# Experts of a small MoE on split operands: gate and up as 512-column matmuls, down with its weights stationary

## The chip, the core and the metric

The kernel runs on one core of one Trainium2 chip. The metric is the device time of one launch in microseconds (us), the median over several runs. A core has a matrix engine (TensorE, PE in the profile), a vector engine (VectorE, DVE), a scalar engine (ScalarE, ACT), GpSimd (POOL), and a queue on SyncE (SP) from which this kernel issues its weight transfers. The engines run side by side and wait for each other by semaphores. Matrix results go to PSUM, everything else lies in SBUF; weights come from HBM by 16 DMA engines.

## The reference

The model has two layers of one kind and two of another, on 256 tokens of width 1024, in fp32. The change touches the mixture of experts in the first kind of layer:

```python
N_GROUPS = 4; EXPERTS_PER_GROUP = 8; D_EXPERT = 256      # D_MODEL = 1024, 256 tokens
...
for g in range(N_GROUPS):
    hg = jax.nn.silu(jnp.einsum('nd,edf->nef', xt, w_g[g])) * jnp.einsum('nd,edf->nef', xt, w_u[g])
    y = y + jnp.einsum('nef,efd->nd', hg * comb[:, g, :, None].astype(hg.dtype), w_d[g])
```

Each token goes to 2 of the 32 experts (`comb` is zero elsewhere). An expert has a gate and an up matrix (1024 x 256 each) and a down matrix (256 x 1024). Around it stand attention branches, two layer norms and, in the second kind of layer, an MLP of width 4096.

## The kernel before

A `Plan` lists all steps in one order; each engine's program walks the same list and does its part of each step. Thus the order of the list is the order of each engine's queue. The weights lie in HBM in the order in which they are used, as blocks of 128 partitions x up to 2048 fp32 (1.05 MB). `take` announces a block, `fetch` steps (SyncE) bring blocks into the next free buffer of a list: three ring buffers, and tiles of other stages that are idle (`PT`, `H`, `V0`, `V1`, `GT`, `YA`, `YB`, which are lent and recalled).

**Raw and split blocks.** Outside the experts, a block is split: ScalarE rounds it to a high half in `fp32r` (L2069, tile `WSh`), VectorE subtracts to get the low half (L1493, tile `WSl`), each in two halves of 1024 elements. TensorE then multiplies high by high, high by low and low by high; each of these matmuls takes one pass. There are three pairs of `WSh`/`WSl`. `ahead` has the next blocks split early, up to `limit` of them; raw blocks are left out. The blocks of the experts are raw (`is_raw`): TensorE reads them as plain fp32 from the buffer, and a plain matmul shows as two records in the trace.

**One expert.** The tokens of an expert, at most 64 (`CAP`), stand as columns of `XG` (feature-major; the gather of all slots precedes the experts). For expert `e`:

- `tokens_of` (ACT L2240): copy 1024 features x 64 tokens to `XE` (in tile `SC`); a register load (L2233) gives the place.
- `expert` c = 0, 1 (PE): eight calls each, tokens stationary (128x64), 256 columns of gate or up moving; gate goes to partitions 0 to 63, up to 64 to 127, so that two calls work side by side in the array.
- ACT L2249 copies the result to `SE`; `turn_h` (PE L1359) transposes it in two pieces; ACT L2245 makes the tanh, DVE L1961 and L1963 make silu(gate) times up, tile `HT` (in `TMP`).
- `down` (PE): four calls, `HT` stationary, 512 columns of the down matrix moving, two side by side; ACT L2266 copies to `YD`; `turn_y` (PE L1378) transposes it in four pieces; ACT L2277 writes it to `YC`.

`down` of expert `e - 1` stands between `expert` and `turn_h` of expert `e`. After the last one `keep_on` gives TensorE four filler matmuls; `turn_ys` (PE L1384) turns `YC`, ACT L2260 and DVE L1971 scale it, and `scatter` adds it up. VectorE has a few steps of other work between the experts (`weight`, `gated`, `embedded`: one an expert from expert 2 on), and the late part of the routing after expert 0. If an expert had more than 64 tokens, a branch (`overflow`) would compute the rest.

## Time and profile before

| | us |
|---|---|
| median of 3 runs | 1938.12 (1936.38 to 1939.8) |
| the profiled execution, its own time | 1939.8 |
| its span in the profile | 1937.6 |
| TensorE busy | 1829.8 (94%) |
| VectorE busy | 1032.1 (53%) |
| ScalarE busy | 864.7 (45%) |
| DMA read from HBM | 423.58 MB, 219 GB/s over the span |

The page cuts the span into 40 slices of 48.4 us; a digit is the busy share in tenths, and the last line what the DMA engines moved:

```profile
PE   7999999998899999998988999999999999999998
PEld 6789874444588898554447889989998889998997
DVE  5876841100478867211008666675446676675444
ACT  5454533333445544433325555354444654344442
DMA  7426179999454353899992533355554533444552
GB/s 284 154 96 239 60 289 421 420 421 421 184 198 150 124 220 120 357 420 421 421 412 101 196 131 116 126 194 177 193 179 171 191 119 124 147 178 174 193 180 84
```

The two runs of nines in the DMA line (slices 7 to 10 and 17 to 21) are the experts of the two layers. A busy digit of TensorE is the time in which some matmul is in the array; it doesn't tell how much of the array works. The chain that ended last names the waits, and how much of the span each kind has:

```profile
PE 67%; DMA 16%; DVE 12%; ACT 3%; issue 1%; POOL 1%; DVEq 0%; SPq 0%; ACTq 0%; POOLq 0%
```

### The profile page before, as it was taken

The page shows a single profiled execution, that of the slowest core. Times are in us where ns is not written, and L with a number is a line of the kernel's source. Part 1 is how long each engine was busy: PE and PEld are TensorE (multiplying, and loading weights), DVE is VectorE, ACT ScalarE, POOL GpSimd, SP SyncE. Part 2 cuts the span into 40 slices and gives each one's busy share as a digit, 9 for nine tenths or more (in the row PEclk, how much of TensorE's full clock was granted, in tenths as well). Part 3 has the DMA queues.
Part 4 walks back from the last instruction along what each step waited for, and adds up shares of the span by engine and source line. Part 5 has one row for each costly group of instructions (what it writes and reads, how often), then busy time and mean ns, then how long its engine had stood idle before and what let it go on. Part 6 is the DMA issues. An engine that isn't in the chain of part 4 may idle for free.

```text
span 1937.6 us, 29536 instructions
## 1 busy us (share of the span) xinstructions
PE 1829.8 (94%) x12240; PEld 1502.3 (78%) x12240; DVE 1032.1 (53%) x1915; ACT 864.7 (45%) x1502; POOL 70.5 (4%) x78
## 2 busy tenths in 40 slices
PE   7999999998899999998988999999999999999998
PEld 6789874444588898554447889989998889998997
DVE  5876841100478867211008666675446676675444
ACT  5454533333445544433325555354444654344442
POOL 2000000000000000000000000000101000000001
PEclk9999999999999999999998999999999999999999
DMA  7426179999454353899992533355554533444552
GB/s 284 154 96 239 60 289 421 420 421 421 184 198 150 124 220 120 357 420 421 421 412 101 196 131 116 126 194 177 193 179 171 191 119 124 147 178 174 193 180 84
DMA packets 61037, 426.63 MB, mean 220 GB/s; under 512 B 6960, under 2 KB 7088, under 8 KB 11872
## 3 DMA queue, kind: packets, MB, share of 16 engines
q1 hardware_dynamic: 59760, 421.65, 57.1%
q8 instruction: 100, 1.64, 0.3%
q0 software_dynamic: 416, 1.81, 0.3%
q10 hardware_dynamic: 720, 1.19, 0.2%
q14 instruction: 41, 0.34, 0.0%
HBM read 423.58 MB, written 1.05 MB: 219 GB/s over the span
## 4 chain that ended last, share of the span: by engine, by line
PE 67%; DMA 16%; DVE 12%; ACT 3%; issue 1%; POOL 1%; DVEq 0%; SPq 0%; ACTq 0%; POOLq 0%
PE bank L1124 53%; PE scp L1124 11%; DMA ring<-wts 7%; DMA H<-wts 5%; DVE WSl L1493 3%; DMA GT<-wts 2%; PE bank L1234 1%; DMA PT<-wts 1%; DMA V<-wts 1%; ACT WSh L2069 1%; DVE sm L1641 1%; ACT SC L2122 1%; PE bank L1261 1%; DVE scp L1639 1%; PE bank L1203 1%
## 5 line engine op out<-in xcount | busy, mean ns | idle before, releaser
L1493 DVE TENSOR_TENSOR WSl<-ring,WSh 128x1024 fp32r<-128x1024 f32 (+2 forms) x404 | 461.2, 1185 | 190.8 <-ACT WSh L2069 189.8
L2069 ACT CAST WSh<-ring 128x1024 fp32r<-128x1024 f32 (+2 forms) x404 | 391.4, 1022 | 172.7 <-PE scp L1124 88.0
L1124 PE MATMUL bank<-XTh,WSh 128*128 128x256 f32 x1216 | 348.1, 286 | 3.6 <-DVE GT L1761 2.5
L1124 PE MATMUL bank<-XTl,WSh 128*128 128x256 f32 x1216 | 344.5, 283 | 0.0
L1124 PE MATMUL bank<-XTh,WSl 128*128 128x256 f32 x1216 | 344.5, 283 | 0.0
L1124 PEld LDWEIGHTS bank<-XTh,WSh 128*128 128x128 f32 x1216 | 233.6, 192 | 6.2 <-DVE WSl L1493 3.0
L1124 PEld LDWEIGHTS bank<-XTl,WSh 128*128 128x128 f32 x1216 | 233.6, 192 | 0.2
L1124 PEld LDWEIGHTS bank<-XTh,WSl 128*128 128x128 f32 x1216 | 233.5, 192 | 0.0
L1961 DVE SCALAR_TENSOR_TENSOR TMP<-TMP,bank 128x128 f32<-128x128 f32 x64 | 18.4, 288 | 393.4 <-ACT TMP L2245 393.4
L1124 PE MATMUL bank<-WSh,XTh 128*128 128x512 f32 (+4 forms) x544 | 202.2, 372 | 12.5 <-DVE WSl L1493 10.8
L1124 PE MATMUL bank<-WSh,XTl 128*128 128x512 f32 (+4 forms) x544 | 200.2, 368 | 0.0
L1124 PE MATMUL bank<-WSl,XTh 128*128 128x512 f32 (+4 forms) x544 | 200.0, 368 | 0.0
L1124 PE MATMUL scp<-WSh,FA 128*128 128x512 f32 x512 | 159.3, 389 | 0.0
L1124 PEld LDWEIGHTS bank<-WSh,XTh 128*128 128x128 f32 x544 | 103.8, 191 | 28.2 <-DVE WSl L1493 11.1
L1124 PE MATMUL bank<-FA,WSh 128*128 128x256 f32 x640 | 116.4, 284 | 0.0
L1124 PEld LDWEIGHTS bank<-WSh,XTl 128*128 128x128 f32 x544 | 103.8, 191 | 14.0
L1124 PEld LDWEIGHTS bank<-WSl,XTh 128*128 128x128 f32 x544 | 104.0, 191 | 13.4
L1124 PE MATMUL bank<-ring,SC 128*64 128x256 f32 x896 | 108.6, 385 | 6.0 <-ACT SC L2266 4.6
L1124 PEld LDWEIGHTS scp<-WSh,FA 128*128 128x128 f32 x512 | 96.1, 188 | 19.9
L2277 ACT COPY A<-bank 128x512 f32 (+1 forms) x64 | 37.7, 589 | 145.8 <-PE bank L1378 145.8
L1124 PEld LDWEIGHTS bank<-FA,WSh 128*128 128x128 f32 x640 | 99.7, 192 | 0.7 <-issue 0.7
L1124 PE MATMUL scp<-WSl,FA 128*128 128x512 f32 x256 | 99.7, 389 | 0.0
(301 smaller groups left out, 2635.5 us busy)
## 6 DMA issues: line engine op xcount, KB each, us to landing
ring<-wts SPq DMA_DIRECT2D x266, 1024.0 KB, 4.9
V<-wts SPq DMA_DIRECT2D x40, 1024.0 KB, 16.3
PT<-wts SPq DMA_DIRECT2D x30, 1024.0 KB, 12.8
H<-wts SPq DMA_DIRECT2D x26, 1024.0 KB, 12.9
GT<-wts SPq DMA_DIRECT2D x12, 1024.0 KB, 17.8
A<-wts SPq DMA_DIRECT2D x8, 1024.0 KB, 7.6
ring<-wts SPq DMA_DIRECT2D x8, 584.0 KB, 6.1
ring<-wts SPq DMA_DIRECT2D x4, 832.0 KB, 5.8
```

Of the source, the lines that this page charges most:

```text
L1124: return nc.tensor.matmul(dst, lhsT, rhs, start=start, stop=stop)
L1203: last = nc.tensor.transpose(bank[u % 4][0:s.w, j * P:(j + 1) * P], src, ident)
L1234: last = nc.tensor.transpose(bank[u % 4][:, j * P:(j + 1) * P], src(t, c), ident)
L1261: last = nc.tensor.transpose(bank[u % 4][:, (j - s.first) * P:(j - s.first + 1) * P], p_at(j // nk)[:, j % nk * P:(j % nk + 1) * P], ident)
L1493: nc.vector.tensor_tensor(lo[:, c], buf[:, c], hi[:, c].bitcast(F32), ALU.subtract).then_inc(*lo_done.inc(("block", i)))
L1639: nc.vector.tensor_tensor(v, v, mask.unsqueeze(1).broadcast_to([P, 4, kl - m0]), ALU.add).then_inc(*dve_done.inc())
L1641: nc.vector.tensor_reduce(mx[:, h], scp[:, h, 0:kl], AX.X, ALU.max).then_inc(*dve_done.inc())
L1961: nc.vector.scalar_tensor_tensor(h, h, 1.0, v[:, :, 0, :], ALU.add, ALU.mult).then_inc(*dve_done.inc())
L2069: nc.scalar.copy(hi[:, c], buffers[s.buffer][:, c]).then_inc(*hi_done.inc(("half", i, k)))
L2122: ins = nc.scalar.activation(SC[:, h, 0:kl], scp[:, h, 0:kl], ACT.Exp, bias=nb[t][:, h:h + 1], scale=SCALE[s.name], accum_out=zs[t][:, h:h ...
L2277: nc.scalar.copy(YC[:, :, bass.ds(first[s.e], CAP)].rearrange("p (h c) s -> p h c s", h=2), bank[u % 4][:, :].rearrange("p (c h s) -> p h ...
```

## The change

The gate and up blocks are now split like the others; only down blocks stay raw. `XE` (moved to tile `FA`) holds the tokens' high half in columns 0 to 63 and their low half in 64 to 127. VectorE makes the low half. One call per 128 features and weight half then has all 128 columns stationary and 512 columns (gate and up) moving, 16 calls an expert; the result is 128x512, rows 0 to 63 from the high tokens and 64 to 127 from the low ones. ScalarE copies 512 columns, TensorE transposes four pieces, VectorE folds the two row halves with a TENSOR_REDUCE into `GU`, and from there on it is as before. `down` turns the operands round: 128x128 pieces of the raw down matrix are stationary, the 64 columns of `HT` move, and the result comes out feature-major. So `turn_y` and `YD` go. In the plan, `limit` changes from 0 to 3 in the experts (1 for expert 0), `YA` and `YB` are recalled one expert earlier, and the place of `ys` and of the splits for the next stage moves ahead of the last `down`.

```diff
     def is_raw(spec):
-        return spec[0][0] in ("w_exp_gate", "w_exp_down")
+        return spec[0][0] == "w_exp_down"
...
-        self.limit = 0
         for e in range(NE):
-            if e == 2:
+            if e == 1:
                 self.recall("YA", "YB")
...
             for c in range(2):
+                self.limit = 3 if e else 1
                 i = self.take(*((name, (l, e // EPG, e % EPG), k, 1, 0, DE) for k in range(4 * c, 4 * c + 4)
                                 for name in ("w_exp_gate", "w_exp_up")))
                 self.add("expert", l=l, e=e, c=c, i=i, u=u)
                 self.release(i)
-                if c == 0 and e >= 2:
-                    self.add("turn_y", l=l, e=e - 2, u=self.bank("act"))
...
+            if e == NE - 1:
+                ys = len(self.split_block)
+                self.split_block.append(("ys", l))
+                self.limit = 2
...
-        self.add("turn_y", l=l, e=NE - 2, u=self.bank("act"))
+        self.pace = 1
         self.keep_on(4)
         self.down(l, NE - 1)
-        ys = len(self.split_block)
-        self.split_block.append(("ys", l))
-        self.pace = 1
         self.recall("PT", "GT", "V1")
-        self.limit = 2
-        self.ahead(len(self.specs) - 1, self.specs[-1])
-        self.add("turn_y", l=l, e=NE - 1, u=self.bank("act"))
...
-        XE = [SCF[:, i * 512:(i + 1) * 512].rearrange("p (k s) -> p k s", k=KD) for i in range(2)]
-        SE = [SCF[:, 1024 + i * 256:1280 + i * 256] for i in range(2)]
-        YD = SCF[:, 1536:2048]
+        XE = [FA[:, i * 1024:(i + 1) * 1024].rearrange("p (k s) -> p k s", k=KD) for i in range(2)]
+        SE = [SCF[:, 1024 + i * 512:1536 + i * 512] for i in range(2)]
+        GU = [TMP[:, 256 + i * 256:512 + i * 256].rearrange("p (g f s) -> p g f s", g=2, f=2) for i in range(2)]
...
                     for k in range(4):
-                        for g in range(2):
-                            last = mm(bank[u % 4][64 * g:64 * g + 64, 0:DE], XE[s.e % 2][:, 4 * s.c + k, :], w[:, k, g, :],
-                                      s.c + k == 0, s.c + k == 4)
+                        for h in range(2):
+                            last = mm(bank[u % 4][:, :], XE[s.e % 2][:, 4 * s.c + k, :], w[h][:, k, :], s.c + k + h == 0, s.c + k + h == 5)
...
-                    for f in range(2):
-                        for h in range(2):
-                            last = mm(bank[u % 4][64 * h:64 * h + 64, :], HT[s.e % 2][:, f, :], w[:, f, h, :], f == 0, f == 1)
+                    for m in range(KD):
+                        for f in range(2):
+                            last = mm(v[:, m, :], w[:, f, m * P:(m + 1) * P], HT[s.e % 2][:, f, :], f == 0, f == 1)
...
+                elif s.kind == "tokens_of":
+                    hi, lo = XE[s.e % 2][:, :, 0:CAP], XE[s.e % 2][:, :, CAP:2 * CAP]
+                    dve.wait_ge(dve_done, "offsets", l)
+                    first = e.value_load(offi[0:1, s.e:s.e + 1], min_val=0, max_val=SLOTS)
+                    dve.wait_ge(act_done, "tokens", l, s.e)
+                    nc.vector.tensor_tensor(lo, XG[:, :, bass.ds(first, CAP)], hi.bitcast(F32), ALU.subtract).then_inc(
+                        *dve_done.inc(("tokens", l, s.e)))
...
+                    dve.wait_ge(pe_done, "bank", u)
+                    nc.vector.tensor_reduce(v.rearrange("p g f s -> p (g f) s"), both, AX.X, ALU.add).then_inc(*dve_done.inc(("bank", u), ("folded", l, s.e)))
```

The order of the instructions changes as follows. On TensorE, one expert in the middle of the first layer before (`SC` holds tokens and `SE`, `TMP` the hidden units, `ring` and `PT` are weight buffers; the last two rows belong to the next expert):

```order
L1124 MATMUL bank<-ring,SC 64x256 [waits dve_done,landed_ring1]
L1124 MATMUL bank<-ring,SC 64x256 x7
L1378 MATMUL bank<-CST,SC 128x128 [waits act_done]
L1378 MATMUL bank<-CST,SC 128x128 x3
L1124 MATMUL bank<-ring,SC 64x256 [waits landed_ring2]
L1124 MATMUL bank<-ring,SC 64x256 x7
L1124 MATMUL bank<-ring,TMP 64x512 [waits dve_done,landed_ring0]
L1124 MATMUL bank<-ring,TMP 64x512 x3
L1359 MATMUL bank<-CST,SC 128x128 [waits act_done]
L1359 MATMUL bank<-CST,SC 128x128
```

And on TensorE after the change (`FA` holds the tokens; of the 16 rows of gate and up, the first two of each half stand here):

```order
L1120 MATMUL bank<-WSh,FA 128x512 [waits lo_done,dve_done]
L1120 MATMUL bank<-WSl,FA 128x512
...
L1120 MATMUL bank<-WSh,FA 128x512 [waits lo_done]
L1120 MATMUL bank<-WSl,FA 128x512
...
L1120 MATMUL bank<-TMP,ring 128x64 [waits dve_done,landed_ring0]
L1120 MATMUL bank<-TMP,ring 128x64 x15
L1353 MATMUL bank<-CST,SC 128x128 [waits act_done]
L1353 MATMUL bank<-CST,SC 128x128 x3
```

The first matmul of an expert waits for VectorE (`lo_done`, `dve_done`) and no more for a landing; the four transposes of the result have gone, and the four left are those of the hidden units.

On VectorE, one expert before, in the same place:

```order
L1961 SCALAR_TENSOR_TENSOR TMP<-TMP,bank 128x128 [waits act_done]
L1963 SCALAR_TENSOR_TENSOR TMP<-TMP,bank 128x128 [waits dve_done]
L1980 TENSOR_SCALAR O<-TMP,rt 128x512
```

And after the change (`offi` is the table of places, `A` holds `XG`):

```order
L1963 TENSOR_REDUCE TMP<-bank 128x256 [waits pe_done]
L1965 SCALAR_TENSOR_TENSOR TMP<-TMP 128x128 [waits act_done]
L1967 SCALAR_TENSOR_TENSOR TMP<-TMP 128x128 [waits dve_done]
L1983 TENSOR_SCALAR TMP<-TMP,rt 128x512
L1482 TENSOR_TENSOR WSl<-PT,WSh 128x1024 [waits hi_done] x2
L1482 TENSOR_TENSOR WSl<-V,WSh 128x1024 [waits pe_done,hi_done]
L1482 TENSOR_TENSOR WSl<-V,WSh 128x1024 [waits hi_done]
L1955 TENSOR_LOAD offi
L1955 ISA x2
L1957 ISA [waits act_done]
L1957 TENSOR_TENSOR FA<-A,FA 128x8x64
```

Between the small steps of one expert and the fold of the next, VectorE's queue now has four halves of low weights, the register load and the tokens' low half.

On ScalarE after the change, at the start of the experts (line 2079 makes the last gates, 2225 empties the gather):

```order
L2079 ACTIVATE V<-bank 128x352 [waits pe_done] x4
L2072 CAST WSh<-A 128x1024 [waits landed_YB]
L2072 CAST WSh<-A 128x1024
L2072 CAST WSh<-A 128x1024 [waits landed_YA]
L2072 CAST WSh<-A 128x1024
L2225 ACTIVATE A<-bank,PC 128x512 [waits pe_done] x4
L2232 CAST FA<-A 128x4x64 [waits act_done]
```

The four casts of expert 0 stand ahead of the first result of the gather; before, nothing stood between.

## Rows read from the trace of the kernel before

**Rows 1.** Windows: start:end, length, busy time per engine, PEclk, DMA share, GB/s.

```profile
270.00:275.00 5.00, 4.05 (x38) 2.35 (x36) 1.39 (x12) 1.17 (x3) 0.00 (x0) 1.00 0.02 5
...
420.00:470.00 50.00, 43.75 (x298) 21.75 (x296) 3.44 (x12) 15.78 (x34) 0.00 (x0) 1.00 1.01 421
```

**Rows 2.** Timeline of TensorE over one expert: start us, us, engine, line, op, count.

```profile
409.08 1.95 PE L1124 MATMUL bank<-GT,SC 128*64 128x256 f32 x16 [0.27 <-ACT SC L2266]
410.95 0.66 PE L1378 MATMUL bank<-CST,SC 128*128 128x128 f32 x4
411.54 1.95 PE L1124 MATMUL bank<-ring,SC 128*64 128x256 f32 x16
413.96 1.94 PE L1124 MATMUL bank<-ring,TMP 128*64 128x512 f32 x8 [0.47 <-DMA ring<-wts]
415.83 0.44 PE L1359 MATMUL bank<-CST,SC 128*128 128x128 f32 x2
416.55 1.95 PE L1124 MATMUL bank<-ring,SC 128*64 128x256 f32 x16 [0.28 <-ACT SC L2266]
```

**Rows 3.** Timeline: TensorE at experts 0, 2, 31 and after, both layers.

```profile
268.37 3.67 PE L1124 MATMUL bank<-A,SC 128*64 128x256 f32 x32
...
279.11 1.95 PE L1124 MATMUL bank<-PT,SC 128*64 128x256 f32 x16
...
492.55 1.95 PE L1124 MATMUL bank<-ring,SC 128*64 128x256 f32 x16 [0.46 <-ACT TMP L2245]
...
507.79 5.00 PE L1384 MATMUL bank<-CST,A 128*128 128x128 f32 x28 [2.15 <-ACT A L2277]
...
791.55 1.95 PE L1124 MATMUL bank<-PT,SC 128*64 128x256 f32 x16
...
1005.01 1.95 PE L1124 MATMUL bank<-ring,SC 128*64 128x256 f32 x16 [0.26 <-ACT SC L2266]
```

**Rows 4.** Timeline of TensorE: the gather, and an attention's weighted sum.

```profile
260.99 7.44 PE L1124 MATMUL bank<-OHT,FA 128*128 128x512 f32 x32
...
682.39 3.68 PE L1124 MATMUL bank<-V,PT 128*128 128x64 f32 x32
```

**Rows 5.** Two timeline rows; then groups by form (busy us, mean ns); a register load.

```profile
693.48 2.36 DVE L1493 TENSOR_TENSOR WSl<-ring,WSh 128x1024 fp32r<-128x1024 f32 x2 [3.24 <-ACT WSh L2069]
692.41 1.99 ACT L2069 CAST WSh<-ring 128x1024 fp32r<-128x1024 f32 x2
...
L1961 DVE SCALAR_TENSOR_TENSOR TMP<-TMP,bank 128x128 f32<-128x128 f32 x64 | 18.4, 288 | 393.4 <-ACT TMP L2245 393.4
L1765 DVE TENSOR_TENSOR H<-H,GT 128x512 f32<-128x512 f32 x24 | 16.6, 692 | 0.8
L1641 DVE TENSOR_REDUCE sm<-scp 128x4 f32<-128x512 f32 x16 | 11.1, 691 | 0.5
L2240 ACT COPY SC<-A 128x512 f32 x62 | 38.6, 622 | 16.1 <-issue 16.1
L2266 ACT COPY SC<-bank 128x512 f32<-128x512 f32 x64 | 37.5, 586 | 70.2 <-PE bank L1124 70.2
L2245 ACT ACTIVATE TMP<-bank 128x128 f32<-128x128 f32 x64 | 18.1, 283 | 2.7 <-PE bank L1359 2.7
L2233 ACTq TENSOR_LOAD <-offi x62: 272/278/293, 272.1 to 1002.0; - x62
```

**Rows 6.** Timeline of VectorE and ScalarE around the start of the experts.

```profile
257.67 0.75 DVE L1941 SCALAR_TENSOR_TENSOR OHT<-TMP,rt,OHT 128x512 fp32r<-128x512 f32 x1
260.27 0.46 ACT L2076 ACTIVATE V<-bank 128x352 f32<-128x352 f32 x1 [1.92 <-PE bank L1124]
262.12 3.50 ACT L2222 ACTIVATE A<-bank,PC 128x512 f32<-128x512 f32 x4 [1.39 <-PE bank L1124]
...
274.11 0.22 DVE L1874 RECIPROCAL sm<-sm 128x1 f32<-128x1 f32 x2
...
276.71 0.16 DVE L1957 TENSOR_TENSOR rt<-rt 128x4 f32<-128x4 f32 x1
```

51 lines of the change are left out of this document (21 added, 30 removed).

## The prediction

> **What bounds the kernel now.** I read the page first, then the windows, the timeline of TensorE over one expert, and last the rows of single instructions. The page says that TensorE is busy for 94% of the span, which tempts one to price everything by TensorE. The windows correct this for the stage that the change touches. In 420 to 470 us, in the middle of the experts of the first layer, the DMA engines are busy all the time (share 1.01) and move 421 GB/s, while VectorE has 3.4 of 50 us to do and ScalarE 15.8 [rows 1]. The reader is to see in the timeline that one expert takes 416.55 - 409.08 = 7.47 us, and that TensorE waits for the landing of a block in it [rows 2]. Three blocks of 1.05 MB are 3.15 MB, which at 421 GB/s are 7.47 us. So an expert costs what its weights cost on the way in, and TensorE's own work fits below: 1.87 and 1.95 us for the halves of gate and up, 0.59 for the four transposes, 1.87 for down, 0.44 for the two transposes that follow, 6.7 in all. Expert 2 starts at 279.11 and expert 31 at 492.55, which is 213.4 us for 29 experts; in the second layer it is 791.55 to 1005.01, 213.5 again [rows 3].
>
> From this follows the question to ask: the bytes stay as they are, so nothing on the engines can make the stage much shorter, and it becomes longer as soon as one engine needs more than 7.47 us for an expert.
>
> **The change, engine by engine, for one expert.** *TensorE.* Gate and up become 16 matmuls of 512 columns on split operands, in place of 16 calls (two side by side) on plain fp32. Such split pieces stand in the gather: 32 in 7.44 us, 0.227 each with the tail taken off [rows 4]. 16 x 0.227 = 3.63 us, against 3.8: a gain of 0.2. The fold to hidden units is 4 transposes where it was 2; four cost 0.59 [rows 2]. The four transposes that turned the result (0.59) go away. Down becomes 16 calls of a 128x128 stationary block of weights with 64 moving columns, each in two passes. Precisely this shape stands in the attention, 32 passes in 3.68 us, 0.110 each without the tail [rows 4]: 32 x 0.110 = 3.52 us against 1.87. With 0.08 for the change of kind between them, TensorE needs 3.63 + 3.52 + 0.59 + 0.08 = 7.82 us. That alone is 0.35 above the DMA's 7.47.
>
> *VectorE.* It now makes the low half of both blocks: four halves of 1024 elements, which follow each other at 1.14 us (a pair lasts 2.36, one 1.22), 4.64 in all with the tail. It loads a register for the place of the expert's tokens (0.28 on ScalarE's queue; the row nearest to it, since VectorE has none in this stage), subtracts for the tokens' low half (a 512 element TENSOR_TENSOR, 0.69), and folds 512 elements from PSUM (TENSOR_REDUCE, 0.69); the two small steps of 0.29 stay [rows 5]. Busy: 4.56 + 0.69 + 0.69 + 0.6 = 6.5 us, below 7.8. But they stand in a ring. The fold waits for the transposes, ScalarE's tanh for the fold, ScalarE's casts stand behind the tanh in its queue, VectorE's halves follow the casts, the tokens' low half stands behind them in VectorE's queue, and the next expert's first matmul waits for it. Around the ring: 0.15 until TensorE's end is seen (an allowance), 0.69 fold, 0.04, 0.28 tanh, 1.06 for the first cast (a pair lasts 1.99), 4.64 the four halves, 0.28 load, 0.69 tokens, 0.04: 7.87 us, and 0.08 of TensorE's tail: 7.9 [rows 5].
>
> The Trainium skill (VectorE: DVE Perf Modes, section The DRAIN you can't avoid) says that a VectorE operation doesn't start before the pipe of the one ahead is empty. The row shows otherwise for this pair, 2.36 where two of 1.22 would be 2.44 without overlap [rows 5]. By the rule the four halves are 4.88 and the ring 8.1, the sum at the end some 15 us higher; by the row it stays at 7.9.
>
> *ScalarE.* Four casts (3.93), the copy of 512 columns from PSUM (0.59), the tokens (0.62), tanh, and the copy to the result (0.59), about 6.0 us; the separate copy for the turned result goes [rows 5]. Its casts come ahead of the copy from PSUM, which the transposes wait for. They end at about 5.1 after the expert's start and the copy at 5.7, while TensorE is in down until 7.2: hidden by 1.5 us. Without that cover, it would cost its excess over 7.2.
>
> *DMA.* A gate block now gives its buffer back after VectorE's second half, one expert ahead of its use. In the period e, its three releases come at about 4.4, 6.7 and 7.3 us, and the block fetched by the second is cast two experts later, some 10 us after its issue; 2.5 of them are the transfer. So the DMA keeps its 7.47 us of work inside 7.9, and costs nothing.
>
> So the two loops stand at 7.82 and 7.9, and I take 7.9 us an expert in place of 213.4 / 29 = 7.36 (the first of them ran below 7.47 on stock). 29 x 7.9 = 229.1. Beside them, fourteen experts carry one more step of VectorE of up to 0.69 us, which was in its idle time; half of a step falls into the wait for the first cast, I count 0.2 each, 2.8. The transposes and sums of the slot weights at expert 10 (8 transposes 1.16, 16 passes at 0.110 1.76) were hidden as well: 2.9. Together 234.8 against 213.4, **+21.4 us a layer**.
>
> **The start of the stage.** ScalarE ends its last piece of the gates at 260.73 and starts on the gather's results at 262.12 [rows 6]. The four casts for expert 0 now stand between: 260.73 + 3.93 = 264.7, so the gather is emptied 2.5 us later, the second half of the tokens is there at 272.2 and its low half at 272.7; VectorE (free at 258.4 [rows 6]) has its four halves by 266.4 and the two sums of X (four pieces of 1024 elements, 1.22 each) and the first tokens' low half by 271.7. The second half of expert 0 starts at 272.8. Then VectorE's queue is the path: expert 0 ends 274.6, copy and tokens of expert 1 276.3, tokens low 277.0, fold 277.7, tanh and small steps 278.7, the late routing (274.11 to 276.87, 2.8 us) [rows 6] 281.5, both blocks that the plan puts there at once 286.1, one more 288.4, load and tokens 289.4. Expert 2 starts at about 289.9 where it is 279.11 now: **+10.8 us a layer**. This is the softest term, since a queue that I put a step too late saves its length: 5 to 14.
>
> **The end of the stage.** From the start of expert 31 to the turning of the result it is 507.79 - 492.55 = 15.24 us now [rows 3]. Then it is 3.71 for the two halves, 3.52 down of 30, 0.59 transposes, 1.9 the filler matmuls (8 passes of 256 columns that have no neighbour, as long as 16 in pairs [rows 2]; they cover the fold, tanh and small steps, 1.7), 3.52 down of 31, 0.15, 0.59 the copy, 0.06: 14.0, **-1.2 us a layer**. The casts for the next stage, which ran ahead of that copy, fall under the longer down.
>
> **The sum.** 21.4 + 10.8 - 1.2 = 31.0 a layer, 62 for two. The profiled execution took 1939.8 us (span 1937.6 and 2.2 around it), which gives 1939.8 + 62 = 2001.8. The median of the runs is 1938.1, 1.7 lower; I say 2001.
>
> **Rivals.** *The ring is longer than its parts (chance 0.27).* VectorE, ScalarE and TensorE are coupled with nearly no slack (7.82 to 7.9), and each added wait of 0.1 or 0.2 us shows in full: a register load that isn't hidden, halves that start only with both casts (another 0.97). At 8.4 us an expert it is 58 x 0.5 = 29 more: 2030. For it speaks that ScalarE is idle for 0.26 us ahead of its tokens with nothing to wait for but the register load (16.1 us in 62) [rows 5]; against it that the same pair of splits runs without gaps elsewhere.
>
> *Only TensorE binds and the start is hidden (0.15).* If the register load and part of the ring overlap, the period is 7.75, and if the queues at the start run ahead, 5 us are lost there: 29 x 7.75 + 5.7 - 213.4 = 17.0, + 5 - 1.2 = 20.8 a layer, 1981.
>
> *The stage stays bound by the DMA and ends sooner (0.04), the other side.* Its place is the end of the stage: if both loops are under 7.47 us, the landing of the last block sets the end as now, and only the end term is left, 2 x -1.2, about 1936. It decides at 7.47. It needs the 64 column passes to cost under 0.100 and the ring to lose 0.4. The rows speak against both. Nor can the stream begin sooner: the DMA stands still at 270 to 275 us (share 0.02) as no buffer is free [rows 1], and the first release of a ring buffer comes at about 275.6 as now. No change at all needs the same and a start that costs what the end gives (0.03).
>
> TensorE is granted full speed (1.00, the 2.4 GHz level) in the window of the experts [rows 1], and pieces of the new width keep their 0.227 over the whole gather [rows 4], so I add nothing for the clock.
>
> **How the numbers follow.** The forecast with its own bounds (7.8 to 8.1 an expert, start 7 to 13) has 0.51 and gives 1989 to 2016. With the rivals at 2030 and 1981, and 2 in 10 left out on both sides, the range is 1980 to 2032. Faster or slower is told here from 0.2% on, 3.9 us: faster 0.04, the same 0.03, slower 0.93.
>
> **What would show it.** In the profile after: DMA share in the middle of the experts at about 0.95 instead of 1.01, VectorE busy for over 80% there, and 7.9 us from one expert's first matmul to the next one's. Down as 32 passes in about 3.7 us, gate and up 16 in 3.8. The first matmul of an expert waits for VectorE's tokens or for nothing, and no longer for the DMA. Expert 2 starts some 30 us after the gather starts. I am wrong where the DMA still stands at 1.01 (then the loops were too dear by my rows), or where ScalarE's copy from PSUM is what the transposes wait for (then the hidden copy was not hidden, and the period is longer).

## The result, and the profile after

The changed kernel takes 1983.34 us (median of 4 runs, 1980.64 to 1985.64), the kernel before 1937.89 in the same comparison: ratio 1.0236, interval 1.0218 to 1.0256. It is 45 us slower. The forecast of slower by well over 0.2% and the range (1980 to 2032) held, the range by 3 us: the bounds of the forecast's own mechanism (1989 to 2016) did not, and 1983 lies inside the range because a rival had been given room there. The single value, 2001, was 18 us too high, and two terms of the sum were off in opposite directions.

In the page of the changed kernel (busy time of each engine, then the chain that ended last by engine) VectorE is busy for 71% of the span, where it was 53%. The share of DMA in the chain has fallen from 16% to 1%, and TensorE's has risen from 67% to 81%:

```profile
PE 1903.1 (96%) x12624; PEld 1733.7 (87%) x12624; DVE 1411.2 (71%) x2301; ACT 1078.1 (54%) x1694; POOL 67.0 (3%) x78
...
PE 81%; DVE 14%; ACT 3%; issue 1%; DMA 1%; POOL 1%; DVEq 0%; ACTq 0%; SPq 0%; POOLq 0%
```

The windows (busy time per engine, then granted clock, DMA share, GB/s) of the middle of the experts, of the start of the stage in either layer, and of the time from the end of the first long wait to expert 2 in either layer:

```profile
420.00:470.00 50.00, 50.00 (x345) 45.67 (x345) 42.37 (x53) 36.73 (x54) 0.00 (x0) 1.00 1.01 421
256.00:300.00 44.00, 37.02 (x194) 30.71 (x193) 35.31 (x61) 29.41 (x41) 0.99 (x2) 0.92 0.73 280
790.00:840.00 50.00, 42.99 (x210) 36.34 (x208) 37.58 (x66) 30.83 (x43) 0.99 (x2) 0.86 0.73 274
281.31:289.48 8.17, 8.17 (x44) 7.40 (x45) 5.18 (x5) 1.37 (x4) 0.00 (x0) 0.69 0.83 302
816.21:827.22 11.01, 11.01 (x45) 10.24 (x45) 5.18 (x5) 1.68 (x4) 0.00 (x0) 0.50 0.84 283
```

Against [rows 1] TensorE has gone from 43.75 to 50.00 us of 50: it no longer waits in the middle of the stage. VectorE went from 3.44 to 42.37 (85%). The DMA engines still show 1.01 there, and the next view shows why this is no sign that they bind. The timeline of TensorE over one expert (start, us, engine, line, operation), as [rows 2] were for the kernel before:

```profile
422.36 0.61 PE L1353 MATMUL bank<-CST,SC 128*128 128x128 f32 x4
422.72 0.49 PE L1120 MATMUL bank<-WSh,FA 128*128 128x512 f32 x1
...
426.27 0.39 PE L1120 MATMUL bank<-WSl,FA 128*128 128x512 f32 x1
426.50 3.68 PE L1120 MATMUL bank<-TMP,H 128*128 128x64 f32 x32
430.01 0.61 PE L1353 MATMUL bank<-CST,SC 128*128 128x128 f32 x4
430.38 0.49 PE L1120 MATMUL bank<-WSh,FA 128*128 128x512 f32 x1
```

No row has an idle time with a releaser behind it. One expert takes 430.38 - 422.72 = 7.66 us: 3.78 for the 16 pieces of gate and up, 3.51 for the 32 passes of down, 0.37 for the four transposes. Three blocks of 1.05 MB in 7.65 us are 411 GB/s, 98% of the 421 that this window moves. So more comes in there than the experts use up, and buffers fill; in other windows of the stage the share is 0.97 to 0.99. The binding engine must be read from the waits, not from the DMA's share. VectorE in the same expert:

```profile
423.01 0.69 DVE L1963 TENSOR_REDUCE TMP<-bank 128x256 f32<-128x512 f32 x1 [0.39 <-PE bank L1353]
...
425.01 2.36 DVE L1482 TENSOR_TENSOR WSl<-ring,WSh 128x1024 fp32r<-128x1024 f32 x2 [0.32 <-ACT WSh L2072]
427.29 2.36 DVE L1482 TENSOR_TENSOR WSl<-GT,WSh 128x1024 fp32r<-128x1024 f32 x2
429.56 0.69 DVE L1957 TENSOR_TENSOR FA<-A,FA 128x512 fp32r<-128x512 f32 x1
430.66 0.69 DVE L1963 TENSOR_REDUCE TMP<-bank 128x256 f32<-128x512 f32 x1 [0.41 <-PE bank L1353]
```

The tokens' low half ends at 430.25, and the matmul that needs it starts at 430.38: VectorE is 0.13 us early. Its fold then waits 0.41 for TensorE. So TensorE leads and VectorE follows closely. Last the marks of the stage, as in [rows 3] (the row at 281.31 is the second half of expert 1 in the first layer, the one at 816.21 the same in the second); the bracket is the idle time ahead of the row, with what ended it:

```profile
274.76 0.50 PE L1120 MATMUL bank<-WSh,FA 128*128 128x512 f32 x1 [0.87 <-DVE FA L1957]
281.31 0.80 PE L1120 MATMUL bank<-WSh,FA 128*128 128x512 f32 x1 [4.44 <-DVE WSl L1482]
289.12 0.61 PE L1353 MATMUL bank<-CST,SC 128*128 128x128 f32 x4
...
514.56 0.49 PE L1120 MATMUL bank<-WSh,FA 128*128 128x512 f32 x1
...
816.21 0.80 PE L1120 MATMUL bank<-WSh,FA 128*128 128x512 f32 x1 [4.42 <-DVE WSl L1482]
826.51 1.06 PE L1353 MATMUL bank<-CST,SC 128*128 128x128 f32 x4
```

The second half of expert 1 waits 4.4 us for its low half, in both layers, and then the granted clock is at the 1.2 GHz level for a while: its mean is 0.69 from there to expert 2 in the first layer, and 0.50 in the second. In the window of the start it is 0.92, which is 0.16 x 44 = 7 us at half clock, and in the second layer 0.86, which is 0.28 x 50 = 14 us. Not all of that is work: the clock falls while TensorE still waits (0.77 over 279 to 280 us, 0.50 from there to the end of the wait). After the four transposes of expert 1 comes expert 2, at 289.48 and 827.22, which is 8.17 and 11.01 us after the end of the wait. The same work at full clock is 1.9 for eight pieces (half of 3.78), 3.51 for down and 0.37 for the transposes, 5.8 in all. So the half clock costs 2.4 and 5.2 us up to expert 2, and 0.85 more in expert 2 of the second layer, which takes 8.50 us.

The same distances, read from the timeline of TensorE in eight kernels of this study, which the experiments explain (us; the gather's first matmul to expert 2, expert 2 to expert 31, expert 31 to the turning of the results; first layer / second layer). Each ratio is to runs of the kernel before that were made beside it:

| kernel | gather to 2 | 2 to 31 | 31 to turning | time, ratio |
|---|---|---|---|---|
| before | 18.12 / 18.10 | 213.44 / 213.46 | 15.24 / 16.06 | 1937.9, 1 |
| changed | 29.92 / 32.78 | 225.08 / 227.28 | 14.29 / 14.29 | 1983.3, 1.0236 |
| old down | 28.26 / 27.49 | 218.16 / 218.19 | 13.34 / 14.03 | 1966.5, 1.0144 |
| new down alone | 20.01 / 19.96 | 221.47 / 221.46 | 13.63 / 13.62 | 1957.9, 1.0108 |
| limit of 2 | 26.07 / 25.89 | 225.17 / 225.16 | 14.29 / 14.28 | 1978.9, 1.0208 |
| limit of 2, late routing | 24.29 / 24.11 | 229.14 / 227.36 | 14.28 / 14.29 | 1979.9, 1.0211 |
| gather first | 31.44 / 32.49 | 225.06 / 226.09 | 14.29 / 14.28 | 1989.8, 1.0249 |
| old down, limit of 2 | 26.12 / 25.91 | 218.78 / 218.03 | 13.32 / 14.04 | 1963.9, 1.0133 |

For the changed kernel this is 11.8 + 11.6 - 0.95 = +22.5 us in the first layer and 14.7 + 13.8 - 1.8 = +26.7 in the second, 49.2 in all, where the two spans differ by 1984.7 - 1937.6 = 47.1. The stage therefore explains the whole loss. The remaining -2.1 lies in other stages.

### The profile page after: what moved, and what is told of

It reads as the page before. It is cut to its first block, busy times and chain, and to the rows that moved or that the text cites. A ratio compares the mean times of both kernels' runs of the same rounds, so it can differ in the third digit from the quotient of the medians.

```text
span 1984.7 us, 31251 instructions
## 1 busy us (share of the span) xinstructions
PE 1903.1 (96%) x12624; PEld 1733.7 (87%) x12624; DVE 1411.2 (71%) x2301; ACT 1078.1 (54%) x1694; POOL 67.0 (3%) x78
## 3 DMA queue, kind: packets, MB, share of 16 engines
HBM read 423.58 MB, written 1.05 MB: 214 GB/s over the span
## 4 chain that ended last, share of the span: by engine, by line
PE 81%; DVE 14%; ACT 3%; issue 1%; DMA 1%; POOL 1%; DVEq 0%; ACTq 0%; SPq 0%; POOLq 0%
PE bank L1120 66%; PE scp L1120 11%; DVE WSl L1482 4%; PE bank L1353 1%; PE bank L1230 1%; ACT WSh L2072 1%; DVE sm L1630 1%; ACT SC L2125 1%; PE bank L1257 1%; DVE scp L1628 1%; POOL sm L2317 1%; PE bank L1199 1%; DMA V<-wts 0%; DVE sm L1435 0%; DVE XTl L1735 0%
## 5 line engine op out<-in xcount | busy, mean ns | idle before, releaser
L1482 DVE TENSOR_TENSOR WSl<-ring,WSh 128x1024 fp32r<-128x1024 f32 (+2 forms) x516 | 594.7, 1197 | 189.3 <-ACT WSh L2072 188.2
L2072 ACT CAST WSh<-ring 128x1024 fp32r<-128x1024 f32 (+2 forms) x516 | 501.7, 1026 | 180.3 <-PE scp L1120 88.0
L1120 PE MATMUL bank<-WSh,FA 128*128 128x512 f32 (+1 forms) x848 | 304.6, 392 | 12.8 <-DVE WSl L1482 8.9
L1120 PE MATMUL bank<-WSl,FA 128*128 128x512 f32 (+1 forms) x680 | 264.3, 389 | 0.0
L1120 PE MATMUL bank<-WSh,XTh 128*128 128x512 f32 (+4 forms) x544 | 201.9, 371 | 12.8 <-DVE WSl L1482 11.1
L1120 PEld LDWEIGHTS bank<-WSh,FA 128*128 128x128 f32 x848 | 158.4, 190 | 46.7 <-DVE WSl L1482 9.7
L1120 PEld LDWEIGHTS bank<-WSl,FA 128*128 128x128 f32 x680 | 129.6, 191 | 24.2
L1120 PEld LDWEIGHTS bank<-WSh,XTh 128*128 128x128 f32 x544 | 103.4, 190 | 28.8 <-DVE WSl L1482 11.6
L1120 PEld LDWEIGHTS bank<-TMP,ring 128*128 128x128 f32 x832 | 101.1, 199 | 2.2
```

Source lines behind the costliest of these rows:

```text
L1120: return nc.tensor.matmul(dst, lhsT, rhs, start=start, stop=stop)
L1482: nc.vector.tensor_tensor(lo[:, c], buf[:, c], hi[:, c].bitcast(F32), ALU.subtract).then_inc(*lo_done.inc(("block", i)))
L2072: nc.scalar.copy(hi[:, c], buffers[s.buffer][:, c]).then_inc(*hi_done.inc(("half", i, k)))
```

## Experiments

**Which half of the change costs what: the old down, and the new down alone.** In the first, everything that belongs to down goes back (also the copy to `YD` and the four transposes, not shown here), and gate and up stay split:

```diff
...
-                    for m in range(KD):
-                        for f in range(2):
-                            last = mm(v[:, m, :], w[:, f, m * P:(m + 1) * P], HT[s.e % 2][:, f, :], f == 0, f == 1)
+                    for f in range(2):
+                        for h in range(2):
+                            last = mm(bank[u % 4][64 * h:64 * h + 64, :], HT[s.e % 2][:, f, :], w[:, f, h, :], f == 0, f == 1)
...
```

> The changed kernel with the old down: hidden units stationary, 512 columns of the down matrix moving, copy to YD and four transposes of the result. Gate and up stay on split operands. Theory (TensorE alone sets the 7.65 us of an expert in the changed kernel, VectorE's ring has 0.13 us to spare): TensorE needs 3.78 + 1.87 + 0.36 + 0.59 = 6.6 us, so the expert falls to the transfer of its blocks, 7.47 us, or to the ring at 7.2 to 7.5. From expert 2 to expert 31 216.6 us or a little more in place of 225.1 (8.5 less a layer), the end of the stage within 1 us of the changed kernel's: 1964 to 1968 us. Rival (VectorE's ring sets 7.65 by itself): the distance stays at 222 to 225 us, and the time at 1976 to 1983. In both the start of the stage stays as late as in the changed kernel (expert 2 some 30 us after the gather starts).

Measured: 1966.49 us, ratio 1.0144 (1.0127 to 1.0161). The distance from expert 2 to 31 is 218.2, nearer to the first theory (216.6) than to the rival (222 to 225). So VectorE's queue by itself needs less than 7.65 us an expert. Two windows, in the middle and where it still has steps of other work:

```profile
420.00:470.00 50.00, 44.40 (x208) 27.12 (x205) 42.37 (x54) 40.53 (x60) 0.00 (x0) 1.00 1.01 421
320.00:370.00 50.00, 47.27 (x234) 29.73 (x234) 46.23 (x60) 41.29 (x61) 0.00 (x0) 1.00 1.01 417
```

TensorE now has 5.6 and 2.7 us to spare of 50, and VectorE is busy for 46.2 in the second. Up to expert 18 of the first layer most experts are 7.27 to 7.37 us apart, many of them with one extra step of VectorE. That is what VectorE's queue needs, and below the transfer's 7.47 as long as the stock of blocks lasts. In the first layer it is 7.44 to 7.48 from expert 21 to 30, the transfer.

In the second, the kernel before gets the new down and what belongs to it, and nothing else:

```diff
...
-                    for f in range(2):
-                        for h in range(2):
-                            last = mm(bank[u % 4][64 * h:64 * h + 64, :], HT[s.e % 2][:, f, :], w[:, f, h, :], f == 0, f == 1)
+                    for m in range(KD):
+                        for f in range(2):
+                            last = mm(v[:, m, :], w[:, f, m * P:(m + 1) * P], HT[s.e % 2][:, f, :], f == 0, f == 1)
...
```

> The kernel before with only the new down (128x64 weight blocks stationary, 64 columns moving); gate and up stay raw, so VectorE has no splits of them. Theory (down alone costs TensorE 1.65 us more an expert, and saves the four transposes of the result): TensorE needs 3.82 + 3.52 + 0.2 to 0.44 = 7.6 to 7.8 us, above the transfer's 7.47. From expert 2 to expert 31 219 to 223 us in place of 213.4; the start of the stage within 2 us of before, as the queues of ScalarE and VectorE there are the old ones; sum +8 to +9 a layer, about 1955 us. Rival (the start of the stage is late because of down and not because of the splits): expert 2 comes some 10 us later here as well, and the time is 1970 or more.

Measured: 1957.88 us, ratio 1.0108 (1.0090 to 1.0125). The timeline of TensorE, one expert:

```profile
425.12 0.39 PE L1355 MATMUL bank<-CST,SC 128*128 128x128 f32 x2
425.44 1.95 PE L1120 MATMUL bank<-ring,SC 128*64 128x256 f32 x16
427.22 1.90 PE L1120 MATMUL bank<-PT,SC 128*64 128x256 f32 x16
429.04 3.79 PE L1120 MATMUL bank<-TMP,V 128*128 128x64 f32 x32
432.67 0.39 PE L1355 MATMUL bank<-CST,SC 128*128 128x128 f32 x2
```

432.67 - 425.12 = 7.55 us and no wait, which is the same in nearly every expert of both layers. VectorE is busy for 3.45 of 50 us here and the start grows only by 1.9 us. So the new down by itself lifts TensorE over the transfer's 7.47 (+8.0 us a layer between experts 2 and 31), and the late start belongs to the splits: with the old down it is +10.1 and +9.4. The two together are no sum: +4.7 by the splits alone, +8.0 by down alone, +11.6 with both, as whichever is the longest loop sets the pace.

**Where is VectorE's limit: one more step for it in each expert.** A TENSOR_TENSOR of 512 columns, whose result nothing reads, behind the small steps:

```diff
+                    nc.vector.tensor_tensor(SCF[:, 0:512], XG[:, 0, 0:SLOTS], XG[:, 1, 0:SLOTS], ALU.add).then_inc(*dve_done.inc())
```

> The changed kernel with one more step of VectorE in each expert, a TENSOR_TENSOR of 512 columns (0.69 us) behind silu(gate) times up, whose result nothing reads. Theory (TensorE sets the period, and the ring through VectorE has 0.13 us to spare, plus 0.3 us of its wait for ScalarE's casts): an expert lengthens by 0.2 to 0.5 us, the time by 12 to 31 us. Rival (the ring sets the period): by the whole 0.69 us, 62 times, 43 us. Rival (the ring is far from binding): no change within 4 us.

Measured: 1998.68 us, ratio 1.0309 (1.0292 to 1.0326), 15 us more than the changed kernel, the first theory's lower part. From expert 17 on an expert takes 7.70 instead of 7.65, but up to there, where VectorE has other steps, mostly 7.8 to 8.1. VectorE's timeline in the two parts, one row per step of interest:

```profile
336.93 0.68 DVE L1963 TENSOR_REDUCE TMP<-bank 128x256 f32<-128x512 f32 x1
338.52 0.68 DVE L1968 TENSOR_TENSOR SC<-A 128x512 f32<-128x512 f32 x1
339.13 0.68 DVE L1987 TENSOR_TENSOR O<-O,TMP 128x512 f32<-128x512 f32 x1
339.73 4.62 DVE L1482 TENSOR_TENSOR WSl<-ring,WSh 128x1024 fp32r<-128x1024 f32 x4
344.98 0.69 DVE L1963 TENSOR_REDUCE TMP<-bank 128x256 f32<-128x512 f32 x1
...
427.30 0.69 DVE L1963 TENSOR_REDUCE TMP<-bank 128x256 f32<-128x512 f32 x1 [0.22 <-PE bank L1353]
```

At 427.30 the fold still waits 0.22 for TensorE: the added 0.60 has eaten the 0.32 of the wait for ScalarE's casts and half of the 0.41 ahead of the fold. Where a step of other work comes on top of the added one (339.13), no wait for TensorE is left: from fold to fold it is 344.98 - 336.93 = 8.05 us, all of it VectorE's own queue and its wait for ScalarE's tanh. So VectorE's limit lies just beside TensorE's 7.65. The changed kernel stands at its edge, and is not yet over it.

**What a pass of down is made of: 32 columns instead of 64.** The kernel leaves out the other 32 columns of every result, so half of the result's tile holds what was there before.

```diff
-                            last = mm(v[:, m, :], w[:, f, m * P:(m + 1) * P], HT[s.e % 2][:, f, :], f == 0, f == 1)
+                            last = mm(v[:, m, 0:32], w[:, f, m * P:(m + 1) * P], HT[s.e % 2][:, f, 0:32], f == 0, f == 1)
```

> The changed kernel with 32 instead of 64 columns of hidden units moving in each pass of down, the 128x128 weight blocks as before; the other 32 columns of the result are left out. It asks what a pass of 0.110 us is made of. Theory (a pass is as long as the load of its 128x128 weights): down keeps its 32 passes in 3.5 us and the expert its 7.65 us, the time stays within 4 us of the changed kernel's 1983. Rival (a pass costs what its columns cost): 32 passes in about 1.8 us, the expert falls to VectorE's and the transfer's 7.3 to 7.5 us, 1964 to 1972 us.

Measured: 2027.12 us, ratio 1.0464 (1.0438 to 1.0490). Neither case named this time. TensorE's timeline, and its window in the middle of the stage:

```profile
432.70 3.65 PE L1120 MATMUL bank<-TMP,ring 128*128 128x32 f32 x32
436.19 0.64 PE L1353 MATMUL bank<-CST,SC 128*128 128x128 f32 x4
...
420.00:470.00 50.00, 50.00 (x309) 44.78 (x308) 39.09 (x48) 34.15 (x48) 0.00 (x0) 0.90 1.01 422
```

On the question asked the first theory held: half the columns, and the 32 passes still take 436.19 - 432.70 = 3.49 us (3.51 with 64). So a pass of 0.110 us is not made of its moving columns. That it is the load of its weights is what is left, though no run changed that load. The Trainium skill (TensorE: Matmul & The Clock Gate, section LDWEIGHTS (loading the stationary operand)) gives the load in ns as its columns divided by 1.2, which makes 107 ns an estimate for 128 columns. The trace agrees, with 0.110 us a pass at 64 moving columns and 0.109 at 32. But the granted clock fell to 0.90 in the same window, where it is 1.00 in the changed kernel. TensorE is shown busy for 50.00 of 50 us in both. The experts at full clock are still 7.6 to 7.8 us apart, but about every second one takes some 9.2 us. From expert 2 to 31 it is 20.3 and 17.6 us more, which is most of the 44 us. The two kernels differ only in how many columns move in down (and in what the left-out columns hold). So a stretch that the profile shows as busy throughout can still lose its clock.

**The start: the limit of 2 at expert 0.** The second half of expert 1 is split ahead of the late routing:

```diff
-                self.limit = 3 if e else 1
+                self.limit = 3 if e else 2
```

> The changed kernel with the limit of 2 instead of 1 at expert 0, so that the second half of gate and up of expert 1 is split ahead of the late routing. Theory (the start is late because VectorE's queue holds the splits of expert 1 behind the routing; the changed kernel's TensorE waits 4.44 us for them at 281.31 us and runs at half clock until about 288): expert 2 starts 2.5 to 4.5 us sooner in each layer, more if the stretch at half clock goes as well; 1974 to 1978 us. Rival (the casts ahead of the gather's results set the start, and the wait only moves): less than 1 us a layer, 1981 to 1984.

Measured: 1978.91 us, ratio 1.0208 (1.0191 to 1.0225), against 1.0236. The wait of 4.44 us in expert 1 is gone:

```profile
274.50 0.66 PE L1353 MATMUL bank<-CST,SC 128*128 128x128 f32 x4 [1.71 <-ACT SC L2250]
276.44 0.80 PE L1120 MATMUL bank<-WSh,FA 128*128 128x512 f32 x1 [1.28 <-DVE FA L1957]
...
256.00:300.00 44.00, 40.02 (x224) 33.72 (x223) 38.96 (x64) 32.36 (x45) 0.99 (x2) 0.96 0.81 311
790.00:840.00 50.00, 44.65 (x264) 38.04 (x263) 44.31 (x72) 36.96 (x52) 0.99 (x2) 1.00 0.82 318
```

Two waits ahead of it have grown instead, to 1.71 for ScalarE's copy and 1.28 for the tokens (0.68 and 0.87 in the changed kernel). The granted clock rises from 0.92 to 0.96 and from 0.86 to 1.00. Expert 2 comes 3.9 and 6.9 us sooner, the second figure being mostly the clock. The theory held for the place, and the time is 0.9 us above its range. The size is less clear: from the gather to the turning of the results the layers are 3.8 and 9.0 us shorter, the two spans differ by 1984.7 - 1976.5 = 8.2, and the medians by 4.4. Part of this is that the profiled execution of the changed kernel (span 1984.7, some 2 us around it) lies 3.5 above its median; the rest went in other stages (see what stays open).

**The same with the late routing one expert later.**

```diff
-            if e == 0:
+            if e == 1:
                 for n in ROUTE_LATE:
```

> The changed kernel with two moves at the start of the experts: the limit of 2 at expert 0 (second half of gate and up of expert 1 split early) and the late routing (2.6 us of small steps on VectorE) one expert later. Theory (the 4.44 us wait of TensorE in expert 1 comes from what stands ahead of those splits in VectorE's queue, and the stretches at half clock, 6.8 us in the first layer and 13.7 in the second, follow from the waits): against the limit alone (1978.9 us) the routing's 2.6 us leave the path of expert 1 in both layers, and come back at expert 2 only as far as its splits were late: 1973 to 1977 us, and no half clock between experts 0 and 2. Rival (work of the same sum only changes place in a full queue): 1977 to 1981 us, as with the limit alone.

Measured: 1979.86 us, ratio 1.0211 (1.0195 to 1.0228), no better than the limit alone: the rival held. Expert 2 does come 1.8 us sooner, but between experts 2 and 31 there are 4.0 and 2.2 us more. In the first layer a stretch at half clock is part of this: expert 3 takes 9.24 us where it is 7.68 in the second. What is taken out of the full queue at one place is given back at the next.

**Casts ahead of the gather's results.** One block instead of two is split before the gather:

```diff
-        self.limit = 2
+        self.limit = 1
         self.ahead(len(self.specs) - 1, self.specs[-1])
```

> The changed kernel with one block instead of two split ahead of the gather, so that two casts of ScalarE (1.95 us) and two halves on VectorE (2.3 us) go from ahead of the gather's results to behind them. Theory (the start of the stage is one full queue on VectorE, from the first splits to the second half of expert 1): it gains nothing, since the halves only change place and the second half of expert 0 now waits for them: expert 2 starts at the same distance from the gather's start as in the changed kernel (29.9 us) or up to 4 us later; 1983 to 1991 us. Rival (as the prediction's first step had it, the casts ahead of the gather's results cost 2.5 us at the start): expert 2 comes 1 to 2.5 us sooner a layer, 1978 to 1981 us.

Measured: 1989.82 us, ratio 1.0249 (1.0232 to 1.0266). Expert 2 starts 31.44 and 32.49 after the gather instead of 29.92 and 32.78. The gather now runs through, but VectorE's halves are late for the second half of expert 0:

```profile
272.09 0.47 PE L1120 MATMUL bank<-WSh,FA 128*128 128x512 f32 x1 [3.49 <-DVE WSl L1482]
```

Within its range the theory held, and the rival, the prediction's own step, did not: taking 1.95 us of casts from ahead of the results saves nothing. Over the whole stage the two layers cancel (+1.5 and -1.5 us), so the 6.5 us more in the time lie elsewhere and are not explained by this edit.

**Both mends, old down and the limit of 2.** The edits are those shown above.

> Both mends of the changed kernel at once: the old down (1966.5 us alone) and the limit of 2 at expert 0 (1978.9 us alone). Theory (steady part and start are separate terms, the first set by TensorE's sum, the second by VectorE's queue): expert 2 starts 3 to 4 us sooner a layer than with the old down alone, 24.5 us after the gather's start, and 218 us lie between expert 2 and 31: 1959 to 1962 us. Rival (with the old down TensorE has room, so that a sooner start only lets it wait for blocks later): the distance from expert 2 to 31 grows by what the start gains, 1965 to 1967 us. In both it stays above the kernel before, 1939 us.

Measured: 1963.92 us, ratio 1.0133 (1.0116 to 1.0150), between the two cases. Expert 2 starts at 26.1 and 25.9, not at 24.5, for a wait now stands ahead of expert 2 itself (first layer):

```profile
287.62 0.80 PE L1125 MATMUL bank<-WSh,FA 128*128 128x512 f32 x1 [3.06 <-DVE FA L1967]
```

The steady part keeps its 218 to 219, so the rival's mechanism failed. Even so mended, the split operands stay 25 us behind the kernel before: the start is 8 us a layer later, and some 5 us more lie between experts 2 and 31.

**The end of the stage in the kernel before.** Three places for the same splits of the next stage's blocks. They stand ahead of the last `turn_y` in the kernel before, whose TensorE waits 2.15 us for ScalarE's copy there [rows 3]. First, behind that `turn_y`:

```diff
-        self.ahead(len(self.specs) - 1, self.specs[-1])
         self.add("turn_y", l=l, e=NE - 1, u=self.bank("act"))
+        self.ahead(len(self.specs) - 1, self.specs[-1])
```

> The kernel before with the splits for the next stage behind the last turning of the result, no more ahead of it. In the kernel before, ScalarE's four casts (2.42 us) stand ahead of its last copy to YC, and TensorE waits 2.15 us for this copy. Theory: the wait falls to 0.77 us in the first layer, and by up to 2 us in the second, where the casts are wider: 1.4 + 2.2 = 3.6 us, about 1935.6 us, ratio 0.998. Rival (the casts are then late for the matmuls that follow, which wait for the next stage's blocks): no change, ratio 1.000.

Measured: 1940.86 us, ratio 1.0010 (1.0001 to 1.0019). The theory's 1935.6 did not come. The stretch from expert 31 to the turning fell to 13.87 and 13.83, just as it had it, but a new wait of 2.10 us for VectorE follows (3.35 in the second layer), whose splits now come ahead of its scaling:

```profile
504.13 1.97 PE L1384 MATMUL bank<-CST,A 128*128 128x128 f32 x16 [0.77 <-ACT A L2277]
508.19 2.63 PE L1384 MATMUL bank<-CST,A 128*128 128x128 f32 x16 [2.10 <-DVE WSl L1971]
```

Counted from expert 31, TensorE reaches the first turned result of the second layer norm (L1234) 0.5 us sooner in the first layer (32.06 for 32.61) and 0.5 later in the second (34.49 for 34.00). So nothing is gained.

Second, the change's own place for them, ahead of the last but one down:

```diff
+            if e == NE - 1:
+                ys = len(self.split_block)
+                self.split_block.append(("ys", l))
+                self.limit = 2
             if e:
                 self.down(l, e - 1)
...
-        ys = len(self.split_block)
-        self.split_block.append(("ys", l))
...
-        self.limit = 2
-        self.ahead(len(self.specs) - 1, self.specs[-1])
```

> The kernel before with the one part of the change that touches the end of the stage alone: the splits for the next stage are placed ahead of the last but one down (in the kernel before: behind the last one). Theory (the distance from expert 31 to the turning of the results shrinks by 1.0 in the changed kernel and by 1.9 with the old down, because ScalarE's casts leave the path): -1.4 to -1.9 us a layer, about 1935 us, ratio 0.998. Rival (the blocks land too late for this place, as this kernel's stage is bound by its transfers, and the casts now hold up the copies of experts 30 and 31): 0 to +4 us a layer, 1939 to 1947 us, ratio 1.000 to 1.004.

Measured: 1948.78 us, ratio 1.0046 (1.0032 to 1.0060), even worse than the rival's upper end. ScalarE's timeline shows the blocks landing late, and the copy of expert 30 behind the casts:

```profile
499.54 1.26 ACT L2069 CAST WSh<-V 128x584 fp32r<-128x584 f32 x2 [3.93 <-DMA V<-wts]
502.12 0.58 ACT L2266 COPY SC<-bank 128x512 f32<-128x512 f32 x1
```

The end grows from 15.24 to 20.28 us, and in the second layer from 16.06 to 22.04. In the changed kernel this place is harmless, with 14.29 us in both layers, as its stage is not bound by transfers. Third, behind the scaling, under the scatter's matmuls:

```diff
-        self.limit = 2
-        self.ahead(len(self.specs) - 1, self.specs[-1])
         self.add("turn_y", l=l, e=NE - 1, u=self.bank("act"))
         for n in range(2):
             for j in range(4):
                 self.add("turn_ys", l=l, n=n, j=j, u=self.bank("dve"), m=ys)
+        self.limit = 2
+        self.ahead(len(self.specs) - 1, self.specs[-1])
```

> The kernel before with the splits for the next stage behind the scaling of the results (turn_ys), under the scatter's matmuls. With the splits directly behind the last turning, TensorE's wait for ScalarE fell from 2.15 to 0.77 us, and a wait of 2.10 us for VectorE came in its place, as VectorE's splits now stood ahead of its scaling; net 1.0 us a layer in the trace, and nothing in the time. Theory (here neither ScalarE nor VectorE has splits ahead of what TensorE waits for, and both stand idle under the scatter): the second layer norm starts 2.8 to 4 us sooner a layer, 1932 to 1936 us, ratio 0.996 to 0.9985. Rival (what is gained here is given back in stretches at half clock or in the following wait): 1937 to 1941 us, ratio 0.999 to 1.001.

Measured: 1936.31 us, ratio 0.9991 (0.9982 to 1.0000). Both waits are down, to 0.77 and 0.25 us, yet VectorE's splits now stand ahead of its sums for the next layer norm, whose first turned result waits 5.37 us for VectorE, where it was 4.20:

```profile
523.94 3.65 PE L1234 MATMUL bank<-CST,H 128*128 128x128 f32 x16 [5.37 <-DVE H L1827]
```

The first turned result comes 1.3 and 1.6 us sooner after expert 31, where the theory had 2.8 to 4. This is the fastest kernel here, by 1.8 us (1938.13 beside it), which is about what can be told from nothing. The time lies between the two cases; the ratio and the mechanism, a gain given back in the following wait, are the rival's.

## Why the prediction was right, and where it was off

**What binds.** That the stage grows once one engine needs more than 7.47 us for an expert is what decided. It is shown by the new down alone: TensorE's sum at 7.55, TensorE never waiting, and 8.0 us more between experts 2 and 31. The other half, that lighter engines do not bring an expert below the time of its transfers, shows with the old down, which falls back to 7.44 to 7.48 once its stock is used up. Of the signs named, these came: VectorE over 80% busy (85%), down in 3.5 us, gate and up in 3.8, expert 2 some 30 us after the gather, no wait for the DMA at an expert's start. One did not: the DMA's share was still 1.01 in that window. By the prediction's own words this would have made it wrong, in that the loops were too dear by its rows; so they were, by 0.25 us an expert, but not below the transfer. The sign could not tell these two apart, as 7.65 us an expert asks for 98% of the rate while buffers fill.

**The period of an expert: the mechanism right, the size too dear.** Predicted 7.9, measured 7.65. Of TensorE's sum, 3.63 + 0.08 for gate and up was 3.78, and 3.52 for down was 3.51. Only the four transposes failed: 0.59 read from [rows 2], 0.37 measured. The row was of transposes between two groups of matmuls of another kind; that its price included what surrounds it is likely, but no run shows it. With 0.37 the sum would have been 7.60. The ring through VectorE, 7.9, was the step that set the forecast, and it was wrong by more. From the fold's start to the tokens' end it is 7.24 us, where the terms gave 7.72. The register load (0.28 in the sum) is hidden, as VectorE does tokens directly behind the last half: 427.29 + 2.36 to 429.56 leaves no gap. The wait for ScalarE's first cast is 0.97 from the end of tanh instead of 1.06. Also the closing was wrong in kind: the tokens' low half lets the next expert's first matmul go, but the next fold waits for transposes that stand ahead of that matmul. Only 7.2 us are VectorE's own loop, and the fold waits about 0.4 for TensorE in a steady expert, so TensorE's 7.65 and not the ring sets the pace. In the Trainium skill (VectorE: DVE Perf Modes, section The DRAIN you can't avoid) "the next op does not start until the 8-stage pipe empties", though one that is not held starts earlier. The pairs lasted 2.36 here as in [rows 5], where two of 1.22 one after the other would be 2.44, so the measurement decides for a small overlap.

**The extras.** Fourteen experts with one more step were priced at 2.8 us a layer; their periods are 7.63 to 7.77, and 225.08 less 29 x 7.655 and the slot weights' 2.6 leaves 0.5 us for all of them. The slot weights were priced at 2.9 and cost 10.24 - 7.65 = 2.6. So the whole term between experts 2 and 31 was 21.4 a layer, and 11.6 and 13.8 were measured. This one term was 2 x 21.4 - 25.4 = 17.4 us too dear over both layers, which is the error of the forecast; what the start cost more (4.9) is about what other stages (-2.1) and the profiled execution's place above the median (3.5) give back. The 2.2 us more of the second layer are the 0.85 of half clock in expert 2 and 1.3 in one expert of 8.95 us: a cast of ScalarE waited 1.06 us there for the landing of its block (at 948.41), and TensorE then 0.91 for the tokens. So the transfers, which the prediction priced at nothing, do show once at 98% of their rate.

**The start.** Predicted +10.8, measured +11.8 and +14.7. The total looks right in the first layer, but that is in part luck, as it is made differently. Without the clock (2.4 and 5.2 us up to expert 2) 9.4 and 9.5 are left, so the queue was priced 1.3 us too dear. The clock, which the prediction put at nothing on the strength of the steady window, was missed: 3.8 us a layer on average. The step with the casts ahead of the gather's results (2.5 us) is not borne out: TensorE waits 0.37 us in the gather for them, and to move half of them gains nothing. No run moved all four. The step with the late splits behind the routing is shown: the limit of 2 takes the 4.44 us wait away.

**The end.** Predicted -1.2, measured -0.95 and -1.8, from the same cause (ScalarE's casts off the path). It holds, though the experiment with this place in the kernel before shows that it is harmful in a stage bound by transfers, which the prediction didn't say.

**The rivals.** The rival in which only TensorE binds, at 1981, came nearest to the time. Its period (7.75) and the binding engine were nearly right, but its start, with half of the delay hidden, was not, nor its 5.7 us of extras, of which some 3 were measured. The measured case is a mixture: the steady part of that rival, and a start as in the forecast, with its cause partly the clock. The rival with a longer ring was refuted by the fold's wait for TensorE. That the stage stays bound by the DMA was refuted by the new down alone.

**What stays open.** Why the limit of 2 gains 12.8 us in the stage and 8.2 in the span. The traces show where the difference is: from the first layer's turning to the second layer's gather it is 268.31 us with the limit of 2 and 265.59 in the changed kernel, at a mean granted clock of 0.97 against 0.99, and behind the second layer's turning 917.53 against 915.91. Runs of one and the same kernel differ as much: nine runs of the changed kernel go from 1980.6 us at a mean granted clock of 0.993 to 1990.8 at 0.987. Whether the edit has a part in it was not tested. The same holds for what the kernel with one block split before the gather lost outside the stage.

## What to carry over

Before pricing an engine's saving, find out what the stage waits for; where it is the transfer of weights, more work on any engine is free only up to the transfer's time, and every engine has its own such limit. A change that takes work from the array can be dearer than it looks by its rows: here half the moving columns saved 0.02 us in 3.51, and the granted clock fell besides. When work is moved in a full queue, look for the wait that appears next: of the seven rearrangements tried here, three gained more than 1 us in the time against the kernel without them (the limit of 2, with either down, and the latest place at the end), and none gained as much as the waits that it took away.

## What the hardware showed that was not expected

- 32 passes with 128x128 weights take 3.51 us with 64 columns moving and 3.49 with 32.
- Yet with 32 columns the granted clock fell from 1.00 to 0.90 in the same window, TensorE shown busy for 50.00 of 50 us in both, and the kernel took 44 us more.
- The granted clock fell during a wait of 4.4 us for VectorE, and the work behind it took 8.17 us in the first layer and 11.01 in the second, where it is 5.8 at full clock.
- Four transposes between down and the split matmuls cost 0.37 us, where four between two halves of plain gate and up cost 0.59 [rows 2].
